# Splitting weight chunks around the two norms of a memory attention

### Which function is being tuned?

```python
h = h + y_mix.astype(h.dtype)
y_mem = memory_cross_attention(rms_norm(h, norm_xattn[l]), rms_norm(mem, norm_mem[l]),
                               xa_w_q[l], xa_w_kv[l], xa_q_gain[l], xa_k_gain[l], xa_w_o[l])

def memory_cross_attention(h, mem_n, w_q, w_kv, q_gain, k_gain, w_o):
    q = rms_norm((h @ w_q).reshape(b, t, MEM_HEADS, MEM_HEAD_DIM), q_gain).astype(F32)
    k, v = jnp.split(mem_n @ w_kv, 2, axis=-1)
    k = rms_norm(k.reshape(b, m, MEM_HEADS, MEM_HEAD_DIM), k_gain).astype(F32)
    ...
    p = jax.nn.softmax(jnp.einsum('bthd,bmhd->bhtm', q, k) * MEM_HEAD_DIM ** -0.5, axis=-1)
```

### What was edited?

The first key chunk is split half by half between the steps of the memory's norm, on ScalarE and on VectorE. ScalarE's table load in front of the tokens' squares is gone. The splits of the third and fourth key chunks (and on ScalarE the copying out of the first two key chunks) now stand ahead of the scaling of the tokens' norm, where they stood behind it. PE's program is unchanged.

```diff
         def act_memory(act, at, l, ahead):
...
-            for c in range(4):
+            def memory_high(c):
                 act.wait_ge(mem_normed, n + c + 1)
                 copy(m_hi[:, 2 * c:2 * c + 2, :], mem_sb[:, 2 * c:2 * c + 2, :]).then_inc(mem_high, 1)
+
+            memory_high(0)
+            memory_high(1)
+            split_hi_half(act, at, 0)
+            memory_high(2)
+            memory_high(3)
+            split_hi_half(act, at, 1)
+            before = at.n["evac"]
             at.add("chunk", 4)
             at.add("evac", 4)
 
-            act_norm(act, at, "chunks")
+            def square(c):
+                act.wait_ge(evacuated, before + c + 1)
+                activate(mix[:, 2 * c:2 * c + 2, :], h[:, 2 * c:2 * c + 2, :], ACT.Square).then_inc(squared, 1)
+
+            square(0)
+            square(1)
+            square(2)
+            split_hi_half(act, at, 0)
+            square(3)
+            split_hi_half(act, at, 1)
             split_hi(act, at)
             evac(0, k_out)
+            act.wait_ge(summed, at.n["norm"] + 1)
+            act_root(act, rstd[:, 0:S], ps[:, 4, 0:S], 1.0 / D, cst("eps")).then_inc(rooted, 1)
             split_hi(act, at)
             evac(1, k_out)
+            act_normed(act, at)
             split_hi(act, at)
             evac(2, k_out)
...
         def dve_memory(dve, at, l, ahead, more):
...
                 last.then_inc(mem_normed, 1)
                 if c:
                     memory_low(c - 1)
+                if c == 2:
+                    split_lo_half(dve, at, 0)
             memory_low(3)
+            split_lo_half(dve, at, 1)
             residual(dve, at, 1, 0 if l else 4)
             residual(dve, at, 2, 0 if l else 4)
-            split_lo(dve, at)
             split_lo_half(dve, at, 0)
             residual(dve, at, 3, 0)
-
-            dve_norm(dve, at, lambda t: sm("g_xattn", KT * l + t, KT * l + t + 1), added=True)
-            for c in range(4):
+            for c in range(1, 4):
+                add_squares(dve, at, c)
+            dve.drain().then_inc(squares_added, 1)
+            split_lo_half(dve, at, 1)
+            split_lo(dve, at)
+            split_lo(dve, at)
+
+            dve_norm(dve, at, lambda t: sm("g_xattn", KT * l + t, KT * l + t + 1), ahead=False)
+            for c in range(2):
                 split_lo(dve, at)
```

More of the change, by code:

```diff
@@ L1797, in act_norm, with act_normed @@
             if split:
-                for c in range(4):
[L1799 to L1802, removed]
+                act_normed(act, at)
+            else:
+                at.add("norm")
+        def act_normed(act, at):
+            for c in range(4):
+                act.wait_ge(normed, 4 * at.n["norm"] + c + 1)
+                copy(x_hi[:, 2 * c:2 * c + 2, :], mix[:, 2 * c:2 * c + 2, :]).then_inc(x_high, 1)
+            for k in ("x", "norm"):
+                at.add(k)
         def act_memory(act, at, l, ahead):
@@ L2439, in build, with dve_norm @@
         MUL, ADD, SUB = ALU.mult, ALU.add, ALU.subtract
-        def dve_norm(dve, at, gain, ahead=True, split=True, added=False):
+        def dve_norm(dve, at, gain, ahead=True, split=True):
             n = at.n["norm"]
[L2444 to L2447, removed]
             def low(c):
```

### Where does the old version spend its time?

How to read it: one execution, slowest core, us unless ns; L and a number is a source line. 1 busy time by engine, 2 the same in 40 slices (tenths; PEclk the granted TensorE clock), 3 DMA queues, 4 the chain that set the end, 5 groups by cost and what they waited for, 6 DMA issues and landing times.

```text
span 2905.8 us, 44016 instructions
## 1 busy us (share of the span) xinstructions
PE 2769.6 (95%) x18570; PEld 2465.5 (85%) x18570; DVE 2148.0 (74%) x2095; ACT 1701.6 (59%) x1775; POOL 117.4 (4%) x112
## 2 busy tenths in 40 slices
PE   7778999998899999999999999999999999999999
PEld 6667999997897888888888888888887799999999
DVE  7885545556646888888888888888888666766676
ACT  5314543357545676767777677667767564445543
POOL 7350000000000000000000000000000000000000
PEclk9889999999999999999999999999999999999999
DMA  5103445543326999999999999999999635544453
GB/s 199 59 2 103 145 135 185 186 160 106 127 92 247 354 343 358 345 348 350 347 349 352 352 341 358 343 357 355 345 354 355 219 131 170 178 130 146 166 183 131
DMA packets 238004, 690.43 MB, mean 238 GB/s; under 512 B 10608, under 2 KB 169456, under 8 KB 178416
## 3 DMA queue, kind: packets, MB, share of 16 engines
q1 hardware_dynamic: 235728, 685.52, 65.9%
q10 hardware_dynamic: 2080, 2.10, 0.2%
HBM read 686.53 MB, written 1.05 MB: 237 GB/s over the span
## 4 chain that ended last, share of the span: by engine, by line
PE 67%; DVE 12%; DMA 9%; ACT 5%; issue 3%; DVEq 2%; POOL 0%; POOLq 0%; ACTq 0%; SPq 0%
PE ps L797 19%; PE ps L799 19%; PE ps L798 19%; DMA ring<-moe 9%; DVE more_lo L3282 3%; DVE w_lo L3282 2%; PE ps L1588 1%; ACT arena L1721 1%; PE ps L835 1%; DVE w_lo L1752 1%; ACT more_hi L1724 1%; DVE mix L2457 1%; ACT w_hi L1736 1%; PE ps L1029 1%; PE ps L1640 1%
## 5 line engine op out<-in xcount | busy, mean ns | idle before, releaser
L1752 DVE TENSOR_TENSOR w_lo<-ring,w_hi 128x1024 fp32r<-128x1024 f32 x362 | 448.6, 1252 | 330.8 <-ACT w_hi L1736 329.2
L1736 ACT ACTIVATE w_hi<-ring 128x1024 fp32r<-128x1024 f32 x362 | 381.0, 1058 | 418.1 <-PE ps L799 402.5
L797 PE MATMUL ps<-x_hi,w_hi 128*128 128x256 f32 x1952 | 560.2, 287 | 17.5 <-DVE w_lo L1752 6.8
L1724 ACT ACTIVATE w_hi<-ring 128x2048 fp32r<-128x2048 f32 x232 | 445.3, 1919 | 188.3 <-DMA ring<-moe 179.0
L798 PE MATMUL ps<-x_lo,w_hi 128*128 128x256 f32 x1952 | 554.2, 284 | 0.0
L799 PE MATMUL ps<-x_hi,w_lo 128*128 128x256 f32 x1952 | 554.0, 284 | 0.0
L3282 DVE TENSOR_TENSOR w_lo<-ring,w_hi 128x2048 fp32r<-128x2048 f32 x232 | 524.1, 2286 | 29.2 <-ACT w_hi L1724 28.5
L797 PEld LDWEIGHTS ps<-x_hi,w_hi 128*128 128x128 f32 x1952 | 376.2, 193 | 26.6 <-issue 18.4
L798 PEld LDWEIGHTS ps<-x_lo,w_hi 128*128 128x128 f32 x1952 | 376.4, 193 | 0.3
L799 PEld LDWEIGHTS ps<-x_hi,w_lo 128*128 128x128 f32 x1952 | 376.3, 193 | 0.0
L1724 ACT ACTIVATE more_hi<-ring 128x2048 fp32r<-128x2048 f32 x115 | 220.7, 1919 | 139.3 <-DMA ring<-moe 136.3
(11 more groups left out here) (394 smaller groups left out, 5023.5 us busy)
## 6 DMA issues: line engine op xcount, KB each, us to landing
ring<-moe SPq DMA_DIRECT2D x347, 1024.0 KB, 6.9
more_raw<-moe SPq DMA_DIRECT2D x115, 1024.0 KB, 7.1
ring<-ffn_w_up SPq DMA_DIRECT2D x44, 1024.0 KB, 5.1
ring<-ffn_w_down SPq DMA_DIRECT2D x22, 1024.0 KB, 4.8
ring<-xa_w_kv SPq DMA_DIRECT2D x16, 1024.0 KB, 5.4
ring<-w_in SPq DMA_DIRECT2D x16, 1024.0 KB, 5.6
ring<-da_w_qkv SPq DMA_DIRECT2D x12, 1024.0 KB, 5.1
ring<-ff_w_gate SPq DMA_DIRECT2D x11, 1024.0 KB, 5.4
```

The source lines that it names most:

```text
L797: mm(o, lhs[0], rhs[0], start=start, stop=False)
L1724: return nc.scalar.activation(o, i, ACT.Copy, **kw)
L1736: nc.scalar.activation(w_hi[:, half_slot(at, half), :], ring[:, s_, half * 1024:half * 1024 + 1024], ACT.Copy).then_inc(hi_ready, 1)
L1752: nc.vector.tensor_tensor(w_lo[:, i, :], ring[:, s_, half * 1024:half * 1024 + 1024], w_hi[:, i, :], ALU.subtract).then_inc(lo_ready, 1)
```

### How fast was the old version?

| what | value |
|---|---|
| time, median of 3 runs | 2916.66 us (2912.02 to 2919.84) |
| profiled execution, its own time | 2907.63 us |
| its span | 2905.8 us |
| PE busy | 2769.6 us (95%) |
| VectorE (DVE) busy | 2148.0 us (74%) |
| ScalarE (ACT) busy | 1701.6 us (59%) |
| share of the chain of waits that ended last: PE, DVE, DMA, ACT | 67%, 12%, 9%, 5% |
| first memory attention, memory's norm to first query chunk | 272.75 to 315.33 us |
| second, the same | 746.47 to 787.06 us |

### What did the forecast say?

PE was taken to set the end, stopping twice in each attention on splits queued behind a norm. Gains of 13.5 + 2.6 - 1.5, about 14.5 us, gave 2902 us, range 2895 to 2911.

### What happened to the run time?

Run time went down by 0.5%.

| | before | after |
|---|---|---|
| time, median of 5 runs | 2912.02 us (2911.02 to 2919.84) | 2899.52 us (2893.96 to 2906.24) |
| ratio, 95% interval | | 0.995 (0.9929 to 0.9971) |
| profiled execution: time, span | 2907.63, 2905.8 us | 2899.52, 2897.7 us |
| first attention: memory's norm to first query chunk | 42.58 us | 35.03 us |
| second attention, the same | 40.59 us | 34.98 us |

The kernel is faster by 12.5 us in the medians, 0.5%; by the interval of the ratio it is 8.4 to 20.7 us. It lost 7.55 and 5.61 us, 13.16 together.

The account below looks back on a forecast made before the run.

Parts of the forecast that it names:

- The long stop and its lower clock: PE, before the second key chunk's second half: stop and slower matmuls behind it go, returning 4.4 + 2.6 and 4.4 + 2.1 us.
- The norm, moved behind the splits, would still be in time: VectorE: normed tokens and the first query chunk's weights ready about half a microsecond to 3 us ahead of PE.
- The earlier first key chunk would run into the sum of squares: PE starts 2.9 us sooner, then waits some 2.4 us; small product 288.0 instead of 289.93, second attention 0.7 sooner: adds 2.6 us.
- The lower clock behind that wait: PE, after the new wait for the sum of squares: a lower clock, for which 1.5 us was taken off the gain.
- The later stages shift with it: Everything behind the two attention stretches was to move earlier by the gain of about 14.5 us.
- The table load, counted inside the other terms: ScalarE: the removed table load's 1.28 us was taken as inside the other sums, with no term of its own.

Follow-up runs that it names:

- run 32: Not a label of a run: the words say that PE had just run 32 matmuls of a single column, for 3.6 us, in every trace.

### Why was the prediction right, and where it was off?

The forecast was 2902 us; 2899.52 was measured, 12.5 us under the kernel before on the same chip, where the forecast's sum was 14.5. The stretches that it reckoned with gave 13.2 us, near the forecast; the later stretches took some 4 us back, against it, so that the total came out so near is in part luck.

The main cause of the gain is that the second key chunk's second half no longer waits behind the tokens' norm. Before, PE stood 4.41 and 4.40 us for its low part and then ran 28 and some 22 matmuls at the lower clock. With only the reordering around the tokens' norm (that low part and the splits of the third and fourth key chunks moved ahead of the scaling), the stretch from the memory's norm to the first query chunk fell from 42.58 and 40.59 us to 35.12 and 35.29, 12.76 us in all, and the kernel's time fell by 6.9 and 8.6 us in two measurements; with the whole change the stretch is 35.03 and 34.98, 13.16 us in all. With only the first key chunk started earlier it fell by 1.63 us in all.

Point by point:

- The long stop and its lower clock, put at 7.0 and 6.5 us: right. PE took 25.4 and 24.9 us from the sum of squares to the first query chunk before, and 18.1 us in both attentions with the reordering alone, where no stop and no lower clock lay between: 7.3 and 6.7 us.
- The norm, moved behind the splits, would still be in time: right. The first half of the first query chunk's weights was ready 1.6 us ahead of PE in both attentions, where half a microsecond to 3 us was forecast, and PE didn't wait there.
- The earlier first key chunk would run into the sum of squares: right. A wait of about 2.4 us was forecast; it was 2.69 and 2.62. The sum starts 1.77 and 0.31 us sooner, counted from the memory's norm, for the 1.9 and 0.7 forecast.
- The lower clock behind that wait, put at 1.5 us for both attentions: too small. From the sum to the first query chunk it took 19.6 us in each, 1.5 more than the 18.1 at full clock, so 2.9 us. With the sum taken one chunk later the wait and the low clock went, and the stretch fell from 35.0 to 32.4 us in both attentions.
- "The later stages shift with it": this step missed. Between the two stretches 4.3 us came back in the first trace of the whole change and 3.5 in the second (435.40 and 434.67 us for 431.14), at a lower granted clock and with the same work. It was 2.1 us with ScalarE's table load put back and 1.6 with PE's sum of squares one chunk later. In the first attention the scores of the last two heads took some 1.7 us more (1.4 in one trace) in all six traces with the reordering, and in neither trace without it, the kernel before and the one with only the earlier first key chunk. At the mixer's end 2.8 us more came in three of the six, and 0.1 to 1.0 in the others. With the reordering alone 4.5 us came back in both traces, which agrees with its kernel time: 12.76 - 4.5 is 8.2 us, and 6.9 and 8.6 were measured.
- The table load, counted inside the other terms: it gave nothing. With it put back the stretch took 34.97 and 35.03 us.

So the rows give less than the kernel's time does: 13.2 - 4.3 is 8.9 us in the first trace of the whole change and 13.2 - 3.5 is 9.7 in the second, where the medians gained 12.5 us (interval 8.4 to 20.7) and 14.3 (10.5 to 20.4). Some of that may be the earlier first key chunk: alone it gained 3.6 us (1.2 to 7.3) for 1.63 in its stretch, and side by side the whole change ran 5.6 us faster than the reordering alone, with overlapping intervals. The 8.9 lies inside its interval and the 9.7 just outside, so a part may be scatter; where the rest lies is not settled.

### What carries over to other kernels?

When an engine runs in order, put the work that another engine needs next ahead of a norm whose result is needed three chunks later: here the reordering alone took 12.8 us off the two stretches. Before starting a consumer earlier, look for the next thing it needs; a 2.9 us stop came back as a 2.7 us one, because the additions that the sum of squares needs were no sooner (done 15.3 us behind the start of the memory's norm, 14.9 before). And a stop's price includes the clock behind it, 1.5 us here for 2.7 us of stop. Measure the stretches that the change doesn't touch as well: here between 1.6 and 4.5 us came back there.

### What did the runs show of the hardware?

A later stretch with the same PE instructions got another clock: from the last scores of the first attention to the next norm the granted clock was 1.00 in the kernel before and with only the first key chunk started earlier, and 0.97, a mean of the two levels, in the other six traces, for 48.3 us against 49.7 to 50.0. PE didn't stop ahead of the fall: it had just run 32 matmuls of a single column for 3.6 us, in every trace, and then the 16 matmuls of the scores took 5.1 to 5.4 us instead of 3.7. What I see differ ahead of that is the history: in the two traces at 1.00 PE had stopped 4.4 or 2.9 us and run slowly some 11 to 17 us ahead of the first query chunk. Whether that decides, and what in it, no run here tells.

A stop of the same length doesn't always bring the lower clock. In the kernel before, 2.88 us ahead of the first key chunk was followed by matmuls of 0.41 us in the first attention, and 2.87 us in the second by none; with the reordering alone it followed in both. A stop of some 3.1 us at the mixer's end was followed at once by the lower clock in three of the eight traces, and not in the other five. The Trainium skill, TensorE: Matmul & The Clock Gate, section "What's actually happening", says that the clock is set by how busy PE has been recently; the rows agree in that it fell behind several of the stops, and they show that the stop's length alone doesn't tell whether it falls.
